# The sum of a Hyena filter's two sides, moved from VectorE to GpSimd

## The chip, the cores and the metric

The kernel runs on one core of a Trainium2 chip. The metric is the device time of one execution in microseconds, the median of the runs that are shown. One further execution was recorded by the hardware profiler; every row below is from that one.

## The reference

The trunk has four layers of one form, `x = x + gate * W_out(mixer(h) * silu(h @ W_gate))`, over two token streams of 512 and 256 tokens with 1024 channels, all in float32. The mixers are RWKV-7, Hyena, a Conformer convolution and RWKV-7 again. The change lies in the Hyena layer, whose mixer is two long convolutions with filters that a small network computes:

```python
def hyena_filters(L, ...):
    ...
    hf = (z @ f_w_out).astype(f32).reshape(L, HYENA_ORDER, 2, WIDTH)
    window = jnp.exp(-t[:, None, None, None] * jnp.abs(f_decay...).reshape(HYENA_ORDER, 2, WIDTH))
    hf = hf * window
    fwd, bwd = hf[:, :, 0], hf[:, :, 1]
    k2 = jnp.concatenate([fwd, jnp.zeros_like(fwd[:1]), jnp.flip(bwd[1:], axis=0)], axis=0)
    k2 = k2 / jnp.sum(jnp.abs(k2), axis=0, keepdims=True)
    return jnp.fft.rfft(k2, axis=0)

def hyena_mixer(...):
    ...
    z = x1 * long_conv(v, K[:, 0], bias[0])
    z = x2 * long_conv(z, K[:, 1], bias[1])
    return (z.astype(h.dtype) * jax.nn.silu(g)) @ w_out
```

Each filter has a forward and a backward side. The transform of the pair needs their sum (its real part) and their difference (its imaginary part).

## The kernel before

The program is written by hand, one instruction stream for each engine, and the engines wait for one another on counting semaphores. Activations stay in SBUF with channels on the partitions. The 1024 channels of the Hyena layer are done in 8 tiles of 128.

The Hyena layer is a software pipeline of 9 passes of `tile(j, ...)`, j from -1 to 7, with a body on each engine. In pass j the convolutions of tile j run ("chain") while the projections and the filter spectra of tile j+1 are made ("nxt"). Pass -1 has only the second part and pass 7 only the first, so filters are made in 8 passes. On VectorE, in the filter part of a pass, the last half of the filter is windowed (`windowed(j, 3, "Fb")`, L1877), two entries are set to zero (L1932), and the step "Fb" is counted on the semaphore `hy_dve`. Then come, in this order:

```python
                    C.mark(v.tensor_tensor(HFS..., hfo[:, :, 0, :], hfo[:, :, 1, :], ALU.add))       # L1935
                    C.mark(v.tensor_tensor(HFD..., hfo[:, :, 0, :], hfo[:, :, 1, :], ALU.subtract))  # L1936
                    at(v, hy_act, HAC, j, "abs")
                    C.mark(v.tensor_tensor(HAS[:, 1, :], HA[:, 4, :], HA[:, 5, :], ALU.add))         # L1938
                    ...
                    v.sem_inc(hy_dve, 1)                                                             # L1942, "sides"
```

`HF` (the windowed filter, 128 x 3072, float32) and `HA` (its absolute values) lie in the buffer BX, `HFS` (the sum of sides) and `HFD` (their difference), 128 x 1536 each, in the buffer BD; the rows show those names. The four adds behind (L1938, L1939, twice L1941) sum the absolute values into `HAS`, for the norm. ScalarE makes `HA` from `HF` (L1351, six instructions) after "Fb", and counts "abs".

TensorE's order in a pass is fixed too: the projections of tile j+1 (`project`, L843) lie between the steps of the chain, the last of them just ahead of the wait for "sides". Then come three batches of `spectrum` (L884), matmuls of 128x256 on HFS and HFD: S (six), D (six), and a last one (four). Between them TensorE waits until ScalarE has copied the banks out (L1301). A float32 matmul counts double in the rows: 6 in the program are 12 rows. VectorE combines the copies in `kernel_side` (L1891 to L1897).

GpSimd (POOL) has no work in this kernel but four memsets of constants at the start.

Of the kernel before, what the change touches and what calls it, by code (L numbers as in the profile page):

```python
# [14 lines left out]
ALU = mybir.AluOpType  # L15
# [4 lines left out]
KT = D // P  # L20
# [88 lines left out]

PER = {"act": {}, "dve": {"mod": 0, "pair": 76, "hy": 188, "cf": 34}}


def trunk_program(nc, a, out, layers=(0, 1, 2, 3)):
# [6 lines left out]
    def sem(name):  # L122
        return ctx.enter_context(nc.semaphore(name))

    with ctx:
# [264 lines left out]
        cfv_ready, cf_tanh, cu_zero, cf_conv, ln_sq = (sem(n) for n in ("cfv_ready", "cf_tanh", "cu_zero", "cf_conv", "ln_sq"))  # L390
        ln_mean, ln_c, ln_t, ln_r, ln_rt, ln_dg, ln_full, ln_j = (sem(n) for n in ("ln_mean", "ln_c", "ln_t", "ln_r", "ln_rt", "ln_dg", "ln_full", "ln_j"))
        hym_ready, hyc_ready, hyd_ready, hyp_ready, hyw_ready = (sem(n) for n in ("hym_ready", "hyc_ready", "hyd_ready", "hyp_ready", "hyw_ready"))
        mlp_full, mlp_arg, mlp_sin = sem("mlp_full"), sem("mlp_arg"), sem("mlp_sin")
        hy_pe, hy_dve, hy_act, hy_u, hy_g = sem("hy_pe"), sem("hy_dve"), sem("hy_act"), sem("hy_u"), sem("hy_g")

# [435 lines left out]
        def pe_hyena(pe, l, product, weights, done):  # L831
            base = plan[(l, "hy")][1]
            def at_(sem_, names, j, name):
                at(pe, sem_, names, j, name)

            def project(j, s, halves=(0, 1)):
                weights((l, "hy"), s, j)
                for h in halves:
                    pe.wait_ge(pj_free[h], j * 4 + (base + s + 1))
                    for k in range(KT):  # L840
                        if j == 0 and s == 0:
                            pe.wait_ge(h_ready, 2 * KT * NRM[l] + h * KT + k + 1)
                        mm = pe.matmul(pj(h), W[:, s, k, :], BH[:, k, tok(h)], start=(k == 0), stop=(k == KT - 1))  # L843
                    mm.then_inc(pj_full[h], 1)

            def skip(j, *names):
                if (j + 1) * len(HPE) + HPE.index(names[0]):
                    pe.wait_ge(hy_pe, (j + 1) * len(HPE) + HPE.index(names[0]))
                for _ in names:
                    pe.sem_inc(hy_pe, 1)  # L850

            def time_major(src):
                for n in range(6):
                    b, o, r = (banks[2], n, src[:, n:LP:4]) if n < 4 else (banks[3], n - 4, src[:, LP + n - 4:T:2])
                    mm = pe.transpose(b[:, o * P:(o + 1) * P], r, ID)
                mm.then_inc(hy_pe, 1)

            def forward():

                for n in (2, 3, 5, 4, 0, 1):  # L860
                    b, o = banks[2 + n // 2], n % 2 * 2 * P
                    for c in range(2):
                        mm = pe.matmul(b[:, o + c * P:o + (c + 1) * P], FWD[:, n * 2 + c, :], HT[:, n, :], start=True, stop=True)
                    if n in (4, 1):
                        mm.then_inc(hy_pe, 1)

            def inverse():

                for n in range(6):
                    o = banks[2][:, n * P:(n + 1) * P] if n < 4 else banks[4][:, (n - 4) * P:(n - 3) * P]  # L870
                    for c in range(2):
                        mm = pe.matmul(o, UP[:, n, c, :], INV[:, n * 2 + c, :], start=(c == 0), stop=(c == 1))
                mm.then_inc(hy_pe, 1)

            def filters(n0):
                for n in range(n0, n0 + 3):
                    rows = H2[n % 2]
                    t = HZ[rows, 1, n:LP:4] if n < 4 else HZ[rows, 1, LP + n - 4:T:2]
                    mm = pe.matmul(banks[5 + n - n0][:, :], t, HFW[rows, :, :], start=True, stop=True)
                mm.then_inc(hy_pe, 1)  # L880

            def spectrum(parts):
                for b, o, n, c, src in parts:
                    mm = pe.matmul(banks[b][:, o * 2 * P:(o + 1) * 2 * P], FWD[:, n * 2 + c, :], src[:, n, :, :], start=True, stop=True)  # L884
                return mm

            def tile(j, par, chain, nxt):
                if chain:
                    at_(hy_dve, HDV, j - 1, "v")
                    at_(hy_act, HAC, j - 1, "i1")  # L890
                    time_major(HX[:, par, 2, :])
                    project(j, 3, (0,))
                    at_(hy_act, HAC, j, "t0")
                    forward()
                    project(j, 3, (1,))
                else:
                    skip(j, "t0", "hi0", "fw0")
                if nxt:
                    project(j + 1, 0, (0,))
                    pe.wait_ge(hyp_ready, j * 32 + 64)  # L900
                    if not chain:
                        pe.wait_ge(mlp_sin, 3)
                        pe.wait_ge(xn_ready, 2 * KT * (NRM[l] + 1))
                    if chain:
                        at_(hy_act, HAC, j - 1, "eL")
                        at_(hy_dve, HDV, j - 1, "rn")
                    filters(0)
                else:
                    skip(j, "Fa")
                if chain:  # L910
                    at_(hy_dve, HDV, j, "u0")
                    inverse()
                else:
                    skip(j, "inv0")
                if nxt:
                    project(j + 1, 0, (1,))
                if chain:
                    at_(hy_dve, HDV, j, "z0")
                    time_major(HX[:, par, 2, :])
                else:  # L920
                    skip(j, "t1")
                if nxt:
                    project(j + 1, 1, (0,))
                if chain:
                    at_(hy_act, HAC, j, "t1")
                    forward()
                else:
                    skip(j, "hi1", "fw1")
                if nxt:
                    project(j + 1, 1, (1,))  # L930
                    at_(hy_dve, HDV, j, "Fa")
                    filters(3)
                    project(j + 1, 2, (0,))
                else:
                    skip(j, "Fb")
                if chain:
                    at_(hy_dve, HDV, j, "u1")
                    inverse()
                else:
                    skip(j, "inv1")  # L940
                if not nxt:
                    return
                project(j + 1, 2, (1,))
                at_(hy_dve, HDV, j, "sides")
                spectrum(((5, 0, 0, 0, HFS), (5, 1, 1, 0, HFS), (6, 0, 2, 0, HFS), (6, 1, 3, 0, HFS), (7, 0, 1, 1, HFS), (7, 1, 3, 1, HFS))).then_inc(hy_pe, 1)
                at_(hy_act, HAC, j, "eS")
                spectrum(((5, 0, 0, 1, HFD), (5, 1, 1, 1, HFD), (6, 0, 2, 1, HFD), (6, 1, 3, 1, HFD), (7, 0, 1, 0, HFD), (7, 1, 3, 0, HFD))).then_inc(hy_pe, 1)
                at_(hy_act, HAC, j, "eD")
                spectrum(((5, 0, 4, 0, HFS), (5, 1, 5, 0, HFS), (6, 0, 4, 1, HFD), (6, 1, 5, 1, HFD)))
                for b in range(2):  # L950
                    for o in range(2):
                        for side in range(2):
                            mm = pe.matmul(banks[7][:, (b * 2 + o) * 2:(b * 2 + o + 1) * 2], HAS[:, b, (o * 2 + side) * P:(o * 2 + side + 1) * P], MEAN[:, 0:2],
                                           start=(side == 0), stop=(side == 1))
                mm.then_inc(hy_pe, 1)

            pe.wait_ge(hyc_ready, 16 * len(HY_CONST))
            tile(-1, 1, False, True)
            for i in range(0, KT // 2 - 1):
                for par in range(2):  # L960
                    tile(i * 2 + par, par, True, True)
            tile(KT - 2, 0, True, True)
            tile(KT - 1, 1, True, False)

# [847 lines left out]
        def dve_hyena(v, C, l):  # L1812
# [86 lines left out]
            def tile(j, par, chain, nxt):  # L1899
# [28 lines left out]
                if nxt:  # L1928
# [3 lines left out]
                        t = C.mark(v.memset(hf[0:1, n, :, 1, :], 0.0))  # L1932
                    C.wait(t)
                    v.sem_inc(hy_dve, 1)
                    C.mark(v.tensor_tensor(HFS.rearrange("p n o c -> p (n o) c"), hfo[:, :, 0, :], hfo[:, :, 1, :], ALU.add))  # L1935
                    C.mark(v.tensor_tensor(HFD.rearrange("p n o c -> p (n o) c"), hfo[:, :, 0, :], hfo[:, :, 1, :], ALU.subtract))  # L1936
                    at(v, hy_act, HAC, j, "abs")
                    C.mark(v.tensor_tensor(HAS[:, 1, :], HA[:, 4, :], HA[:, 5, :], ALU.add))  # L1938
# [33 lines left out]
                    tile(i * 2 + par, par, True, True)  # L1972
            tile(KT - 2, 0, True, True)
            tile(KT - 1, 1, True, False)

        @block.vector
        def _(v):
# [239 lines left out]
```

## Time and profile before

| | |
|---|---|
| median of 3 runs | 3971.61 us (3970.16 to 3988.41) |
| the profiled execution | 3973.26 us, of which the span is 3971.5 us |
| TensorE busy | 3442.5 us, 87% of the span |
| VectorE busy | 2095.4 us, 53% |
| ScalarE busy | 1155.9 us, 29% |
| GpSimd busy | 0.2 us |
| passes of the Hyena layer that make filters | 8, from about 1494 to 2067 us of the span |

A busy share is a mean over stages with different limits. Whether an instruction costs time is read from the waits in its own stage.

### The profile page before, as it was taken

To read this page: it belongs to the slowest core of one execution; us is meant where nothing else is said; L and a number is where in the kernel's file an instruction comes from. 1 tells how busy PE (TensorE), PEld (TensorE's weight loads), DVE (VectorE), ACT (ScalarE), POOL (GpSimd) and SP (SyncE) were. 2 spreads that over 40 slices of the span, in tenths; PEclk is the share of its full clock that TensorE was granted. 3 is DMA by queue.
4 is the path that set the end of the run, shared out by engine and by line. 5 is a ranking of instruction groups with operands and counts; after the bars stand their busy time and mean duration, and the time that the engine had idled before them with its cause. 6 is when DMAs were issued, how large, how long until landed. Compare 5 with 4: busy or idle time off the path is not lost. (4 is left out here: it accounts for less than half of the span.)

```text
span 3971.5 us, 97319 instructions
## 1 busy us (share of the span) xinstructions
PE 3442.5 (87%) x41860; PEld 2486.1 (63%) x41860; DVE 2095.4 (53%) x4085; ACT 1155.9 (29%) x2840; POOL 0.2 (0%) x4
## 2 busy tenths in 40 slices
PE   5998889888989799899887999489888888888978
PEld 4566766766776656566555555355667666766665
DVE  2454554454454336777772599624545554554442
ACT  3132333333333233333321211221333332333330
POOL 0000000000000000000000000000000000000000
PEclk9999999989899899999998999599999999999989
DMA  5111111111120231101102111020100000000003
GB/s 181 39 56 41 62 34 46 57 40 46 51 67 23 71 107 43 32 33 32 43 27 75 54 50 56 14 93 32 36 13 14 15 19 13 14 15 19 16 17 109
DMA packets 65856, 179.31 MB, mean 45 GB/s; under 512 B 9104, under 2 KB 22544, under 8 KB 65424
## 3 DMA queue, kind: packets, MB, share of 16 engines
q1 hardware_dynamic: 53472, 144.02, 11.0%
q10 hardware_dynamic: 11952, 29.04, 2.0%
q8 instruction: 331, 5.42, 0.5%
q14 instruction: 101, 0.83, 0.1%
HBM read 157.30 MB, written 15.73 MB: 44 GB/s over the span
## 5 line engine op out<-in xcount | busy, mean ns | idle before, releaser
L1722 DVE SCALAR_TENSOR_TENSOR RBF<-bank,ID 128x256 bf16<-128x256 f32 x480 | 192.8, 421 | 419.6 <-PE bank L635 410.7
L978 PE MATMUL bank<-BY,W 128*128 128x384 f32 x1024 | 346.1, 498 | 39.8 <-DVEq L1788 27.1
L843 PE MATMUL bank<-BH,W 128*128 128x384 f32 x1024 | 342.2, 489 | 3.9 <-ACT HX L1278 3.3
L978 PEld LDWEIGHTS bank<-BY,W 128*128 128x128 f32 x1024 | 197.0, 195 | 174.1 <-DVEq L1788 28.2
L843 PEld LDWEIGHTS bank<-BH,W 128*128 128x128 f32 x1024 | 191.3, 191 | 134.2 <-issue 13.8
L1079 PE MATMUL bank<-BH,W 128*128 128x384 f32 x768 | 250.4, 487 | 0.3 <-ACT BH L1429 0.3
L978 PE MATMUL bank<-BZ,W 128*128 128x384 f32 x640 | 213.1, 497 | 17.7 <-DVE BZ L2049 17.7
L1768 DVE SCALAR_TENSOR_TENSOR CACC<-CU,CV,CACC 128x798 f32<-128x798 f32 x232 | 224.1, 1041 | 0.0
L796 PE MATMUL bank<-BD,W 128*128 128x384 f32 x512 | 205.2, 524 | 12.6 <-DVEq L1584 12.6
L1079 PEld LDWEIGHTS bank<-BH,W 128*128 128x128 f32 x768 | 145.6, 190 | 104.6 <-ACT BH L1429 3.5
L755 PE MATMUL bank<-BH,W 128*128 128x384 f32 x512 | 208.6, 537 | 1.2 <-ACTq L1450 1.2
L978 PEld LDWEIGHTS bank<-BZ,W 128*128 128x128 f32 x640 | 124.3, 195 | 106.5 <-issue 17.9
L755 PE MATMUL bank<-BX,W 128*128 128x384 f32 x512 | 187.7, 501 | 0.0
L635 PE MATMUL bank<-LN,Z 64*64 64x64 f32 x4608 | 162.4, 219 | 11.7 <-DVE Z L1732 7.6
L589 PE MATMUL bank<-AR,BK 64*64 64x128 f32 x1536 | 131.4, 340 | 47.1 <-DVE BK L1697 47.1
L635 PEld LDWEIGHTS bank<-LN,Z 64*64 64x64 f32 x4608 | 147.3, 135 | 24.6 <-issue 15.2
L589 PEld LDWEIGHTS bank<-AR,BK 64*64 64x64 f32 x1536 | 119.4, 178 | 58.1 <-DVE BK L1697 53.3
L576 PE MATMUL bank<-BK,AR 64*64 64x64 f32 x1536 | 65.7, 245 | 94.3 <-DVE MOD L1613 63.8
L1732 DVE TENSOR_TENSOR Z<-Z,bank 128x256 f32<-128x256 f32 x288 | 109.3, 416 | 47.6 <-PE bank L645 45.1
L1193 ACT COPY RHS<-bank 128x128 f32<-128x128 f32 x192 | 51.0, 266 | 286.4 <-PE bank L690 198.5
L1128 ACT ACTIVATE SQ<-BX 128x384 f32<-128x384 f32 x64 | 33.5, 523 | 344.4 <-DVE BX L1521 344.4
L645 PE MATMUL bank<-ZB,RBF 64*64 64x64 bf16 x3840 | 119.7, 195 | 15.0 <-DVE RBF L1722 12.1
(294 smaller groups left out, 6496.2 us busy)
## 6 DMA issues: line engine op xcount, KB each, us to landing
W<-in_mod_w SPq DMA_DIRECT2D x96, 512.0 KB, 3.6
W<-in_rw_w_in SPq DMA_DIRECT2D x68, 512.0 KB, 3.6
W<-in_hy_w_in SPq DMA_DIRECT2D x32, 512.0 KB, 4.1
x_scratch<-BX ACTq DMA_DIRECT2D x32, 384.0 KB, 4.4
W<-in_cf_w_in SPq DMA_DIRECT2D x24, 512.0 KB, 3.5
W<-in_rw_w_out SPq DMA_DIRECT2D x16, 512.0 KB, 4.3
W<-in_hy_w_out SPq DMA_DIRECT2D x8, 512.0 KB, 3.8
W<-in_cf_w_out SPq DMA_DIRECT2D x8, 512.0 KB, 4.1
```

Source lines behind the costliest of these rows:

```text
L576: mm = pe.matmul(SC[1 - d][rows, c * CH:(c + 1) * CH], AR[rows, p, d, c, 0, :], BK[rows, d, c, 0, :], start=True, stop=True)
L589: mm = pe.matmul(PJ[d][rows, c * P:(c + 1) * P], BK[rows, d, c, 1, :], AR[rows, p, d, c, :, :], start=True, stop=True)
L635: mm = pe.matmul(NB[d][rows, c * CH:(c + 1) * CH], lhs, rhs, start=True, stop=True)
L645: mm = pe.matmul(NB[d][rows, GT + c * CH:GT + (c + 1) * CH], RBF[rows, d, c, :], ZB[rows, d, c, :], start=True, stop=True)
L755: mm = pe.matmul(pj(h), W[:, s, k, :], src[:, k, tok(h)], start=(k == 0), stop=(k == KT - 1))
L796: mm = pe.matmul((SQB, YB)[h][:, 0:HALF], W[:, 2, k, :], BD[:, k, tok(h)], start=(k == 0), stop=(k == KT - 1))
L843: mm = pe.matmul(pj(h), W[:, s, k, :], BH[:, k, tok(h)], start=(k == 0), stop=(k == KT - 1))
L978: mm = pe.matmul(pj(h), lhs(k), rhs(k, h), start=(k == 0), stop=(k == nk - 1))
L1079: mm = pe.matmul(CB[s][h][:, 0:HALF], W[:, s, k, :], BH[:, k, tok(h)], start=(k == 0), stop=(k == KT - 1))
L1722: v.scalar_tensor_tensor(RBF[:, d, :, :], xout(d), -1.0, bc(ID2[:, 1 if r < NBF else 0, :], GC), ALU.mult, ALU.add).then_inc(ir_ready, 1)
L1732: v.tensor_tensor(z, z, uout(d), ALU.add).then_inc(z_ready, 1)
L1768: ins = v.scalar_tensor_tensor(dst, src, w, dst, ALU.mult, ALU.add)
```

## The change

VectorE's addition into HFS is taken out of the pass, and a new block on GpSimd makes the same addition: it waits for "Fb" of each pass, adds, and counts a new semaphore `hfs_ready`. TensorE waits for that semaphore as well as for "sides" before the batch S. The count of VectorE's marks in two passes goes from 188 to 186.

```diff
-PER = {"act": {}, "dve": {"mod": 0, "pair": 76, "hy": 188, "cf": 34}}
+PER = {"act": {}, "dve": {"mod": 0, "pair": 76, "hy": 186, "cf": 34}}
...
+        hfs_ready = sem("hfs_ready")
...
                 at_(hy_dve, HDV, j, "sides")
+                pe.wait_ge(hfs_ready, j + 2)
                 spectrum(((5, 0, 0, 0, HFS), ...
...
                     v.sem_inc(hy_dve, 1)
-                    C.mark(v.tensor_tensor(HFS.rearrange("p n o c -> p (n o) c"), hfo[:, :, 0, :], hfo[:, :, 1, :], ALU.add))
                     C.mark(v.tensor_tensor(HFD.rearrange("p n o c -> p (n o) c"), hfo[:, :, 0, :], hfo[:, :, 1, :], ALU.subtract))
                     at(v, hy_act, HAC, j, "abs")
...
+        @block.gpsimd
+        def _(g):
+            hfo = HF.rearrange("p n (o s c) -> p (n o) s c", o=2, s=2)
+            for j in range(-1, KT - 1):
+                at(g, hy_dve, HDV, j, "Fb")
+                g.tensor_tensor(HFS.rearrange("p n o c -> p (n o) c"), hfo[:, :, 0, :], hfo[:, :, 1, :], ALU.add).then_inc(hfs_ready, 1)
```

On VectorE the place is between the zeroing of two entries and the sums of absolute values. Before, in the second of the 8 passes:

```order
L1932 MEMSET BX 1x2x128 [waits dve_step]
L1932 MEMSET BX 1x2x128
L79 REGISTER_ALU
L1935 TENSOR_TENSOR BD<-BX 128x1536 [waits dve_step]
L1936 TENSOR_TENSOR BD<-BX 128x1536
L401 REGISTER_ALU
L1938 TENSOR_TENSOR HAS<-BX 128x512 [waits hy_act]
L1939 TENSOR_TENSOR HAS<-BX 128x512
```

And now:

```order
L1934 MEMSET BX 1x2x128 [waits dve_step]
L1934 MEMSET BX 1x2x128
L79 REGISTER_ALU
L1937 TENSOR_TENSOR BD<-BX 128x1536 [waits dve_step]
L402 REGISTER_ALU
L1939 TENSOR_TENSOR HAS<-BX 128x512 [waits hy_act]
L1940 TENSOR_TENSOR HAS<-BX 128x512
```

One of the two additions of 1536 columns is gone, and the sums of absolute values, which wait for ScalarE's step "abs" (hy_act), stand directly behind the one that is left.

GpSimd's whole program after the change is this:

```order
L2217 ISA
L2217 MEMSET const-float32-0.0 128x1
L2217 MEMSET const-float32-1.0 128x1
L2217 MEMSET const-bfloat16-1.0 128x1
L2217 MEMSET const-uint8-127 128x1
L1977 UNCONDITIONAL_BRANCH [waits barrier_Pool_Activation_PE_DVE_SP_gather]
L1982 ISA
L1982 TENSOR_TENSOR BD<-BX 128x1536 [waits hy_dve] x8
```

The addition is its only work, once in each of 8 passes, behind one wait for VectorE's count.

On TensorE the place is the start of the batch S, with the last projection ahead of it and the batch D behind. Now it reads:

```order
L844 MATMUL bank<-BH,W 128x384 x7
L885 MATMUL bank<-BD,FWD 128x256 [waits hfs_ready,hy_dve]
L885 MATMUL bank<-BD,FWD 128x256 x5
L885 MATMUL bank<-BD,FWD 128x256 [waits hy_act]
L885 MATMUL bank<-BD,FWD 128x256 x5
```

Nothing moved there; the first matmul of S, which waited for hy_dve alone, now waits for both counts.

## Rows read from the trace of the kernel before

**Rows 1.** The page's first part: busy us, share of the span, instructions.

```profile
PE 3442.5 (87%) x41860; PEld 2486.1 (63%) x41860; DVE 2095.4 (53%) x4085; ACT 1155.9 (29%) x2840; POOL 0.2 (0%) x4
```

**Rows 2.** TensorE's waits, 1490 to 2100 us: releaser, us in total, times, longest.

```profile
PE bank L884 <- ACT BX L1301: 26.4, 16, 1.7
PE bank L884 <- DVEq L1942: 25.4, 8, 3.4
```

**Rows 3.** Timeline of one pass, VectorE: start, us, engine, line [idle before <- releaser].

```profile
1586.23 0.54 DVE L1932 MEMSET BX<- 1x256 f32 x2
1586.92 1.76 DVE L1935 TENSOR_TENSOR BD<-BX 128x1536 f32<-128x1536 f32 x1
1588.60 1.75 DVE L1936 TENSOR_TENSOR BD<-BX 128x1536 f32<-128x1536 f32 x1
1590.27 0.68 DVE L1938 TENSOR_TENSOR HAS<-BX 128x512 f32<-128x512 f32 x1
...
1591.59 1.42 DVE L1941 TENSOR_TENSOR HAS<-HAS,BX 128x512 f32<-128x512 f32 x2
...
1596.82 2.33 DVE L1824 SCALAR_TENSOR_TENSOR HX<-HU,HV,HX 128x512 f32<-128x512 f32 x4 [0.40 <-DVE BY L1950]
1599.27 0.69 DVE L1891 TENSOR_TENSOR HG<-BX 128x512 f32<-128x512 f32 x1
```

**Rows 4.** The same pass, ScalarE.

```profile
1586.87 3.23 ACT L1351 ACTIVATE BX<-BX 128x512 f32<-128x512 f32 x6 [0.80 <-DVEq L1934]
```

**Rows 5.** The same pass, TensorE: the batches S, D and the last.

```profile
1593.12 4.49 PE L884 MATMUL bank<-BD,FWD 128*128 128x256 f32 x12 [3.38 <-DVEq L1942]
1599.26 2.86 PE L884 MATMUL bank<-BD,FWD 128*128 128x256 f32 x12 [1.65 <-ACT BX L1301]
1603.77 1.99 PE L884 MATMUL bank<-BD,FWD 128*128 128x256 f32 x8 [1.65 <-ACT BX L1301]
```

**Rows 6.** The two additions over all passes: ns min/median/max, first and last start.

```profile
L1935 DVE TENSOR_TENSOR BD<-BX x8: 1758/1759/1761, 1509.2 to 2042.9; 128x1536 f32<-128x1536 f32 x8
L1936 DVE TENSOR_TENSOR BD<-BX x8: 1749/1751/1754, 1510.9 to 2044.6; 128x1536 f32<-128x1536 f32 x8
```

**Rows 7.** Timeline of the first pass (j = -1).

```profile
1509.20 1.76 DVE L1935 TENSOR_TENSOR BD<-BX 128x1536 f32<-128x1536 f32 x1
1511.26 3.22 ACT L1351 ACTIVATE BX<-BX 128x512 f32<-128x512 f32 x6
1514.52 0.69 DVE L1938 TENSOR_TENSOR HAS<-BX 128x512 f32<-128x512 f32 x1 [1.89 <-ACT BX L1351]
```

**Rows 8.** GpSimd's timeline, first and last of its four instructions.

```profile
0.24 0.10 POOL L2209 MEMSET const-float32-0.0<- 128x1 f32 x1 [0.24 <-issue]
...
0.34 0.10 POOL L2209 MEMSET const-uint8-127<- 128x1 uint8 x1
```

**Rows 9.** Windows around S: stretch, length, busy us (count) by engine, granted clock, DMA.

```profile
1589.80:1593.10 3.30, 0.00 (x0) 0.00 (x0) 3.14 (x5) 1.29 (x4) 0.00 (x0) 0.99 0.46 159
1594.00:1595.00 1.00, 1.00 (x4) 0.73 (x4) 0.96 (x2) 0.00 (x0) 0.00 (x0) 0.50 0.00 0
1596.50:1597.00 0.50, 0.50 (x3) 0.44 (x3) 0.18 (x1) 0.00 (x0) 0.00 (x0) 1.00 0.00 0
```

**Rows 10.** The batch S in the other seven passes.

```profile
1517.37 4.54 PE L884 MATMUL bank<-BD,FWD 128*128 128x256 f32 x12 [1.93 <-DVEq L1942]
1668.81 5.49 PE L884 MATMUL bank<-BD,FWD 128*128 128x256 f32 x12 [3.38 <-DVEq L1942]
1745.49 4.40 PE L884 MATMUL bank<-BD,FWD 128*128 128x256 f32 x12 [3.38 <-DVEq L1942]
1821.09 4.54 PE L884 MATMUL bank<-BD,FWD 128*128 128x256 f32 x12 [3.39 <-DVEq L1942]
1896.84 4.52 PE L884 MATMUL bank<-BD,FWD 128*128 128x256 f32 x12 [3.39 <-DVEq L1942]
1972.56 5.49 PE L884 MATMUL bank<-BD,FWD 128*128 128x256 f32 x12 [3.38 <-DVEq L1942]
2049.07 4.19 PE L884 MATMUL bank<-BD,FWD 128*128 128x256 f32 x12 [3.21 <-DVEq L1942]
```

**Rows 11.** Timeline of TensorE: a batch of 24 after little and after much idling.

```profile
1581.73 2.84 PE L872 MATMUL bank<-INV,UP 128*128 128x128 f32 x24
2083.99 4.84 PE L872 MATMUL bank<-INV,UP 128*128 128x128 f32 x24 [7.08 <-DVEq L1861]
```

## The prediction

> **What bounds the kernel now.** I read the shares first: TensorE is busy for 87% of the span, VectorE for 53%, GpSimd for nothing [rows 1]. So an instruction taken from VectorE is worth time only where TensorE stands still for it. The table of TensorE's waits in the Hyena layer tells where that is: 25.4 us in 8 waits for VectorE's step "sides", and 26.4 us in 16 waits for ScalarE's copies [rows 2]. The first of these is the place of the change, at most 3.4 us a pass.
>
> The timeline of one pass shows what lies inside that wait. TensorE stands still for 3.38 us and starts the batch S at 1593.12 [rows 5]. VectorE meanwhile makes the sum of sides from 1586.92, the difference from 1588.60, then four sums of absolute values from 1590.27 [rows 3]; the last of them ends at 1591.59 + 1.42 = 1593.01, and S starts 0.11 later. In this stretch VectorE has no gap: it is what S waits for.
>
> But a second chain runs alongside. ScalarE makes the absolute values from 1586.87, in 3.23 us, so until 1590.10 [rows 4]. VectorE takes them up at 1590.27, 0.17 us after they were ready. That 0.17 us is all the slack there is between the two chains.
>
> **What is removed.** The sum of sides takes 1.76 us, the same in all 8 passes [rows 6]; the difference starts 1.68 us after it, since they overlap a little. Read from VectorE alone, the change would bring S forward by 1.68 us in each pass. It cannot: without the sum, the difference would run from 1586.92 to 1588.67, and VectorE would then stand still until the absolute values come. In the first pass, where ScalarE is late, the hand-over can be measured: absolute values end at 1511.26 + 3.22 = 1514.48, VectorE goes on at 1514.52, 0.04 later [rows 7]. So in the others the four sums would start at 1590.10 + 0.04 = 1590.14 in place of 1590.27, and S is brought forward by 0.13 us. In the first pass nothing is gained, VectorE waits there already. Seven passes by 0.13 us make 0.9 us: that is the whole gain if GpSimd's work costs nothing. What is late next is ScalarE.
>
> **What is added.** GpSimd's addition starts with "Fb", as ScalarE's absolute values do. No row shows GpSimd at such work: its four memsets of 128x1 take 0.10 us each [rows 8]. From below I take VectorE's 1.76 us for the same addition [rows 6], since nothing suggests that GpSimd adds faster. The nearest row for a slower engine is ScalarE's: it goes once over the same 3072 columns of HF, one after the other, in 3.23 us [rows 4], and an adder that takes in its two operands of 1536 columns in turn has that same count to read. I take 3.23 us, and twice that, 6.46 us, as the upper end, for an engine that needs two of ScalarE's steps a column. The Trainium skill (GPSIMD Engine Reference, section on side-by-side cycle accounting) gives 4497 ns for an addition of 2048 float32 columns; scaled to 1536 that is 3.37 us, an estimate of mine from that page, and no run here shows it yet.
>
> Alone, such an addition is hidden: from 1586.87 until S starts at 1593.12 there are 6.2 us, which hides 3.23 us with 3 us over. TensorE's second wait then costs nothing, since both counts are waited for by one matmul. The new ISA instruction at the start of GpSimd's stream lies in front of its first wait, which is not released before 1509 us [rows 7].
>
> **The question is whether VectorE keeps its speed meanwhile.** If the two engines can work on SBUF operands at once, the cover holds. If one stands still while the other works, the addition has only changed the engine that names it: it is still in line, and longer. Then, from 1586.92, the difference (1.75) and GpSimd's addition (3.23) come one after the other, in whichever order, and the four sums start after 1.75 + 3.23 = 4.98 us, not after 1590.27 - 1586.92 = 3.35 us as now. S is 1.63 us later. In the first pass there is room: the four sums start 1514.52 - 1509.20 = 5.32 us after the pair began [rows 7], more than 4.98, so nothing is lost there. Seven passes by 1.63 make **11.4 us**.
>
> All that S is late is passed on: D waits for the copies of S, the last batch for those of D (1.65 us each time) [rows 5], and VectorE's work behind "sides", which ends at 1596.82 + 2.33 = 1599.15, just ahead of its use of the copies at 1599.27 [rows 3], shifts with it. Nothing in the pass gives the time back.
>
> The rows bear on the question only from one side: ScalarE and VectorE read HF at the same time, from 1586.92 on, and both keep their usual times [rows 3, 4]. So two readers of one buffer don't collide as such. No row shows GpSimd beside VectorE. The Trainium skill (SBUF — State Buffer, section on who interferes with whom) speaks against the change: a VectorE instruction with two SBUF inputs and a GpSimd instruction that reads SBUF contend for a shared read interface, and the second to issue fully blocks. By that rule and the other page's 3.37 us the sum would be 7 x (1.75 + 3.37 - 3.35) = 12.4 us slower; without the rule, 0.9 us faster. All five VectorE instructions in this stretch have two SBUF inputs, and no run here has shown the rule.
>
> **The clock.** The wait before S costs more than its length. The granted clock is 0.99 while TensorE idles, 0.50 in most of S, and 1.00 again towards its end [rows 9]. S takes 4.19 to 5.49 us over the eight passes, mean (4.49 + 4.54 + 5.49 + 4.40 + 4.54 + 4.52 + 5.49 + 4.19) / 8 = 4.71 [rows 5, 10], while D, the same 12 rows at full clock, takes 2.86 [rows 5]: 1.85 us lost on average, between 1.33 and 2.63. After a much longer idle stretch, 7.08 us, a batch of 24 takes 4.84 in place of 2.84 us [rows 11]: 2.00 lost. So a wait that grows from 3.4 to 5.0 us costs about 2.00 - 1.85 = 0.15 us more a pass, 7 x 0.15 = 1.1 us. For the bounds all passes may fall to either end: 8 x (1.33 - 1.85) = -4.2 us, 8 x (2.63 - 1.85) = +6.2 us. A wait of 1.93 us, in the first pass, already cost as much (4.54) [rows 10], so shortening the 3.38 us by 0.13 us doesn't rescue the clock.
>
> **The sum.** One after the other: 11.4 + 1.1 = 12.5 us on the profiled execution's own 3973.26, which stands 1.65 us above the median of the runs. On the median: 3971.6 + 12.5 = **3984 us**, 0.3% slower. What a measurement of this kernel can tell from no change is about 0.5%, 19.9 us; this stays below it.
>
> **The rivals.**
> 1. Side by side (chance 0.28). VectorE isn't slowed, S comes 0.13 us earlier in seven passes: 3971.6 - 0.9 = 3970.7 us, not slower. For it speaks that ScalarE and VectorE share the buffer without loss. It decides as soon as GpSimd's addition needs less than 6.2 us and delays none of VectorE's five.
> 2. One after the other, and GpSimd slower than ScalarE's pass (chance 0.14). At 4.85 us, the middle between 3.23 and 6.46, the four sums start 6.60 us after the pair began: 3.25 late in seven passes, 1.28 in the first, 24.0 us together: 3995.6 us. At 6.46 us it is 7 x 4.86 + 2.89 = 36.9 us, 4008.5. The bound of 19.9 us is passed where 7 x (d - 1.60) + (d - 3.57) = 19.9, at d = 4.33 us. That GpSimd needs more than one step a column speaks for it; no row speaks against.
> 3. The change does what its words suggest (chance 0.03): 1.68 us off each of seven passes, 3971.6 - 11.8 = 3960 us. Against it stands ScalarE's end at 1590.10 [rows 4]; it would need the absolute values to become faster too.
>
> My forecast has the remaining 0.55. That it is more likely than side by side is a choice: the rows leave both open, and what lies between them, a VectorE that is slowed for part of the addition, is nearer to the forecast in sign.
>
> **How the numbers follow.** The forecast's own range runs from 3984 - 1.1 - 4.2 = 3979 to 3984 - 1.1 + 6.2 = 3989. The range reaches down to side by side with the clock's lower end, 3970.7 - 4.2 = 3967, and up to 3994, which takes in the nearer half of the second rival. Slower by over 0.5% holds only the part of rival 2 beyond 4.33 us and some of the forecast's upper tail: 0.14. Faster by over 0.5% would need more than rival 3: 0.02. The rest, 0.84, is no measurable change.
>
> **What the changed kernel's profile would show.** Right: GpSimd's addition at 3 to 3.6 us, not overlapping VectorE's difference, or overlapping one that takes 5 us in place of 1.75; the sums of absolute values from about 1.6 us later in the pass; TensorE's 8 waits before S at about 25.4 + 11.4 = 37 us. Side by side: VectorE's five instructions at their old durations, an idle of some 1.4 us on VectorE released by ScalarE's L1351, and the waits before S at about 24.5 us. Wrong in another way: TensorE released by GpSimd and not by "sides" would mean an addition of over 6 us, or one that begins only after the sums; then both forecast and first rival fall.

## The result and the profile after

| | before | after |
|---|---|---|
| median of 22 runs each | 3974.45 us (3969.07 to 3988.41) | 3989.57 us (3978.29 to 3999.97) |
| ratio of after to before | | 1.0032, interval 1.0022 to 1.0041 |
| the profiled execution | 3973.26 us | 3991.11 us, span 3989.3 |

The kernel became slower by 0.32%; on 3974.45 us that is 12.7 us, between 8.7 and 16.3 (the two medians lie 15.1 us apart, inside that interval). The forecast was 12.5 us.

The timeline of the second filter pass of the changed kernel, engine by engine, answers to [rows 3 to 5]. Where a bracket names DVEq, a count made by VectorE ended the wait. VectorE:

```profile
1590.52 0.55 DVE L1934 MEMSET BX<- 1x256 f32 x2
1591.22 5.05 DVE L1937 TENSOR_TENSOR BD<-BX 128x1536 f32<-128x1536 f32 x1
1596.20 0.68 DVE L1939 TENSOR_TENSOR HAS<-BX 128x512 f32<-128x512 f32 x1
```

GpSimd, ScalarE, TensorE:

```profile
1591.21 3.45 POOL L1982 TENSOR_TENSOR BD<-BX 128x1536 f32<-128x1536 f32 x1 [74.29 <-DVEq L1936]
1591.16 3.23 ACT L1353 ACTIVATE BX<-BX 128x512 f32<-128x512 f32 x6 [0.81 <-DVEq L1936]
1599.04 5.33 PE L885 MATMUL bank<-BD,FWD 128*128 128x256 f32 x12 [5.01 <-DVEq L1943]
```

GpSimd and VectorE begin within 0.01 us of each other. GpSimd needs 3.45 us for the sum, and VectorE's difference, 1.75 us before, now takes 5.05: GpSimd's whole duration and 1.60 more. ScalarE, which reads the same HF in the same microseconds, keeps its 3.23 us. The sums of absolute values start 1596.20 - 1591.22 = 4.98 us after the pair began, where before they started 3.35 us after the sum of sides, and TensorE's wait grows from 3.38 to 5.01.

All eight passes are alike in this. The two lines (ns min/median/max, first and last start):

```profile
L1982 POOL TENSOR_TENSOR BD<-BX x8: 3441/3447/3453, 1513.5 to 2060.8; 128x1536 f32<-128x1536 f32 x8
L1937 DVE TENSOR_TENSOR BD<-BX x8: 5045/5054/5055, 1513.5 to 2060.8; 128x1536 f32<-128x1536 f32 x8
```

TensorE's waits in the Hyena layer, beside [rows 2] (releaser, us in total, times, longest):

```profile
PE bank L885 <- DVEq L1943: 36.8, 8, 5.0
PE bank L885 <- ACT BX L1303: 26.4, 16, 1.7
```

The wait for "sides" went from 25.4 to 36.8 us, by 11.4; the wait for ScalarE's copies did not move. The groups of instructions by line give the matmuls' own time (busy, mean ns of one | idle before them), first of the kernel before, then of the changed one:

```profile
L884 PE MATMUL bank<-BD,FWD 128*128 128x256 f32 x256 | 76.5, 458 | 51.9 <-ACT BX L1301 26.4 <-DVEq L1942 25.4
```

```profile
L885 PE MATMUL bank<-BD,FWD 128*128 128x256 f32 x256 | 80.5, 476 | 63.3 <-DVEq L1943 36.8 <-ACT BX L1303 26.4
```

The same 256 rows take 4.0 us more. Together 15.4 us in this execution, which agrees with the measured 8.7 to 16.3. From the first sum of sides to the start of the last S the changed kernel takes 15.2 us more (539.9 us before, 555.1 after), so nearly all of it is passed on. Its whole span is 17.8 us longer, but 4.3 us of that lie ahead of the first sum of sides (1509.20 before, 1513.48 after), where nothing was changed, so they are variation between executions; so are about 2 us that it is shorter behind the last S.

One more row is worth a look, the page's shares of the changed kernel:

```profile
PE 3444.5 (86%) x41860; PEld 2492.3 (62%) x41860; DVE 2108.2 (53%) x4077; ACT 1155.8 (29%) x2840; POOL 27.8 (1%) x12
```

VectorE has 8 additions fewer (4085 to 4077 instructions) and yet is busy for 12.8 us more than in [rows 1]. Here an instruction that stands still counts as busy; only its duration, beside that of the same form elsewhere, tells.

### The profile page after: what moved, and what is told of

Its sections match the earlier page's. It is cut to its first block and busy times, and to the rows that moved or that the text cites. A ratio compares the mean times of both kernels' runs of the same rounds, so it can differ in the third digit from the quotient of the medians.

```text
span 3989.3 us, 97329 instructions
## 1 busy us (share of the span) xinstructions
PE 3444.5 (86%) x41860; PEld 2492.3 (62%) x41860; DVE 2108.2 (53%) x4077; ACT 1155.8 (29%) x2840; POOL 27.8 (1%) x12
## 5 line engine op out<-in xcount | busy, mean ns | idle before, releaser
L844 PE MATMUL bank<-BH,W 128*128 128x384 f32 x1024 | 342.0, 489 | 3.9 <-ACT HX L1280 3.3
L1081 PE MATMUL bank<-BH,W 128*128 128x384 f32 x768 | 250.4, 487 | 0.3 <-ACT BH L1431 0.3
L797 PE MATMUL bank<-BD,W 128*128 128x384 f32 x512 | 207.6, 530 | 12.6 <-DVEq L1586 12.6
L756 PE MATMUL bank<-BH,W 128*128 128x384 f32 x512 | 199.4, 517 | 1.2 <-ACTq L1452 1.2
L636 PEld LDWEIGHTS bank<-LN,Z 64*64 64x64 f32 x4608 | 148.2, 135 | 24.7 <-issue 15.2
L885 PE MATMUL bank<-BD,FWD 128*128 128x256 f32 x256 | 80.5, 476 | 63.3 <-DVEq L1943 36.8
L646 PE MATMUL bank<-ZB,RBF 64*64 64x64 bf16 x3840 | 121.2, 197 | 15.2 <-DVE RBF L1724 12.0
```

Of the source, the lines that this page charges most:

```text
L636: mm = pe.matmul(NB[d][rows, c * CH:(c + 1) * CH], lhs, rhs, start=True, stop=True)
L646: mm = pe.matmul(NB[d][rows, GT + c * CH:GT + (c + 1) * CH], RBF[rows, d, c, :], ZB[rows, d, c, :], start=True, stop=True)
L756: mm = pe.matmul(pj(h), W[:, s, k, :], src[:, k, tok(h)], start=(k == 0), stop=(k == KT - 1))
L797: mm = pe.matmul((SQB, YB)[h][:, 0:HALF], W[:, 2, k, :], BD[:, k, tok(h)], start=(k == 0), stop=(k == KT - 1))
L1081: mm = pe.matmul(CB[s][h][:, 0:HALF], W[:, s, k, :], BH[:, k, tok(h)], start=(k == 0), stop=(k == KT - 1))
```

## The experiments

The theory after the result: GpSimd's reading of SBUF and a VectorE instruction with two operands in SBUF exclude each other. The first rival: they clash over HF, which both read, and other data would do no harm. The second: any GpSimd work slows VectorE. Four kernels test the conditions, each with the kernel before as its base, VectorE keeping all its work, and a GpSimd instruction beside it whose result is not used. The kernel before was run again beside all of them: its median was 3977.51 us with the first four kernels and 3975.43 us with the last four. A difference in microseconds is the ratio taken on that median; each kernel has 4 to 12 runs.

**Other data.**

```diff
+            v.wait_ge(gp_done, KT - 1)
             tile(KT - 2, 0, True, True)
...
+        @block.gpsimd
+        def _(g):
+            out = BY[:, 6:8, :].rearrange("p k (n c) -> p (k n) c", c=P)
+            for j in range(-1, KT - 2):
+                at(g, hy_dve, HDV, j, "Fb")
...
+                g.tensor_tensor(out, FWD[:, :, :], INV[:, :, :], ALU.add).then_inc(gp_done, 1)
```

> The kernel before, with VectorE making both sum and difference as it did, and beside them a GpSimd addition of the same size (128x1536) of two constant tensors (FWD and INV) into rows of BY that are not in use yet; it starts at Fb in the first 7 passes and nothing waits for it. Theory (the two engines exclude each other where both read two SBUF operands, whatever the data): VectorE's sum takes about 3.45 + 1.6 = 5.05 us in place of 1.76 in those passes, its difference keeps 1.75, S comes 3.45 us later in six passes and 1.5 in the first: 22 us slower, with the clock's share 22 to 27, about 3996 to 4002. Rival (they clash over HF, which both read): VectorE's durations stay, no change within 2 us.

Measured: 4003.34 us, ratio 1.0059, interval 1.0039 to 1.0079, so 23.5 us slower. The second pass, GpSimd and VectorE:

```profile
1597.77 3.46 POOL L1985 TENSOR_TENSOR BY<-FWD,INV 128x1536 f32<-128x1536 f32 x1 [75.60 <-DVEq L1935]
1597.79 5.07 DVE L1936 TENSOR_TENSOR BD<-BX 128x1536 f32<-128x1536 f32 x1
1602.77 1.75 DVE L1937 TENSOR_TENSOR BD<-BX 128x1536 f32<-128x1536 f32 x1
```

No tensor is shared, and the instruction that starts beside GpSimd's still takes 5.07 us; the next one, when GpSimd is done, has its old 1.75. The waits before S are 46.7 us, 21.3 more than before. VectorE does wait once for GpSimd's count, ahead of pass 6, but the last addition is long done by then and the wait costs nothing in the trace. The rival of the shared data falls.

**Writing only.** The same with `g.memset(out, 0.0)`.

> As the run on other data, but GpSimd's instruction only writes: a memset of the same 128x1536 columns. Theory (it is the reading that excludes): VectorE's sum stays at 1.76 us, no change within 2 us. Rival (any GpSimd work on SBUF, or the write port, blocks VectorE): the sum is longer by the memset's duration, which may be 1.3 to 3.4 us, and the kernel is 8 to 25 us slower.

Measured: 3976.9 us, ratio 1.0001, interval 0.9992 to 1.0011. The memset's timeline row, and VectorE's sum over all passes:

```profile
1582.54 1.38 POOL L1985 MEMSET BY<- 128x1536 f32 x1 [76.35 <-DVEq L1935]
L1936 DVE TENSOR_TENSOR BD<-BX x8: 1759/1759/1760, 1504.8 to 2037.5; 128x1536 f32<-128x1536 f32 x8
```

GpSimd writes 1536 columns in 1.38 us beside VectorE's sum, and the sum keeps 1.76 us. GpSimd at work is harmless here as long as it only writes; the waits before S are 25.6 us, 25.4 before.

**One operand.** The same with `g.tensor_copy(out, FWD[:, :, :])`.

> As the run on other data, but GpSimd's instruction is a copy of 128x1536 columns with one operand. Theory (any read of SBUF by GpSimd excludes a VectorE instruction with two SBUF inputs): VectorE's sum is longer by the copy's own duration d, taken to be 1.3 to 3.4 us, and the kernel slower by about 6 d, 8 to 22 us. Rival (only GpSimd's two-operand form excludes): 1.76 us as before, no change.

Measured: 3990.74 us, ratio 1.0032, interval 1.0017 to 1.0048, so 12.7 us slower (6.8 to 19). Second pass:

```profile
1594.38 1.47 POOL L1985 COPY BY<-FWD 128x1536 f32<-128x1536 f32 x1 [76.28 <-DVEq L1935]
1594.41 3.05 DVE L1936 TENSOR_TENSOR BD<-BX 128x1536 f32<-128x1536 f32 x1
```

The copy takes 1.47 us, and VectorE's sum 1.47 + 1.58 = 3.05. One operand is enough; the price is close to GpSimd's duration. The waits before S rose to 33.3 us, by 7.9, close to six passes of the 1.3 us by which the sum grew; the matmuls of the three batches took 2.5 us more as well (79.0 against 76.5).

**Beside operands in PSUM.** An addition of half the size, started after the step "z0": `at(g, hy_dve, HDV, j, "z0")` and `out[:, 0:6, :]`, `FWD[:, 0:6, :]`, `INV[:, 0:6, :]`.

> As the run on other data, but the GpSimd addition is of half the size (128x768, about 1.75 us) and starts after the step z0, where VectorE multiplies three banks of PSUM with HF in windowed (1.89 us together, one operand in SBUF, one in PSUM). Theory (only VectorE instructions with two SBUF inputs are excluded): the three keep 0.68 us each, GpSimd's addition runs beside them, no change within 2 us. Rival (VectorE stands still beside any GpSimd addition): the first of the three takes about 2.4 us.

Measured: 3976.51 us, ratio 0.999, interval 0.998 to 0.9999. That ends just below 1, so no loss; a gain of 0.1% isn't explained by the trace, whose waits before S are 25.6 us, 25.4 before. Second pass:

```profile
1563.75 1.82 POOL L1985 TENSOR_TENSOR BY<-FWD,INV 128x768 f32<-128x768 f32 x1 [77.02 <-DVEq L1914]
1563.93 1.89 DVE L1878 TENSOR_TENSOR BX<-bank,BX 128x512 f32<-128x512 f32 x3 [0.31 <-DVE HX L1869]
```

GpSimd reads two operands for 1.82 us, VectorE works through the same stretch with one operand in a bank of PSUM and one in SBUF, and needs the 1.89 us that it needed before. So a VectorE instruction that takes one of its two operands from PSUM is not held up, and the rival that any GpSimd reading slows VectorE falls too. A VectorE instruction with a single operand, in SBUF, was not tried.

The Trainium skill (SBUF — State Buffer, section on who interferes with whom) says just this of the read interface that the two engines share: a VectorE instruction with two SBUF inputs contends with a GpSimd instruction that reads SBUF, not with one that only writes, and the later one blocks entirely. The four runs agree, with 5.07, 1.76, 3.05 and 1.89 us. In the passes shown VectorE is the later one, by 0.02 us in the first run; that GpSimd stands still when it comes second, no run here shows.

**Who is first.** The changed kernel, with GpSimd's sum released by VectorE's difference.

```diff
-                    C.mark(v.tensor_tensor(HFD..., ALU.subtract))
+                    v.tensor_tensor(HFD..., ALU.subtract).then_inc(hfd_ready, 1)
...
-                at(g, hy_dve, HDV, j, "Fb")
+                g.wait_ge(hfd_ready, j + 2)
                 g.tensor_tensor(HFS..., ALU.add).then_inc(hfs_ready, 1)
...
                 at_(hy_act, HAC, j, "eS")
+                pe.wait_ge(hfd_ready, j + 2)
```

> The changed kernel, but GpSimd's sum starts only when VectorE's difference is done. Theory (what counts is the sum of the two, not who is first): the difference takes 1.75 us again, the first sum of absolute values, which ScalarE would let start 1.4 us later, stands still until GpSimd ends, and S starts within 0.2 us of the changed kernel's time in its pass: about 12.7 us slower than before. Rival (the loss is a matter of order): VectorE keeps its durations and the kernel is within 2 us of the kernel before.

Measured: 3993.96 us, ratio 1.0048, interval 1.0033 to 1.0063, so 19.1 us slower (13.1 to 25), which overlaps the changed kernel's 1.0022 to 1.0041. Second pass, GpSimd, VectorE and TensorE:

```profile
1586.85 3.43 POOL L1983 TENSOR_TENSOR BD<-BX 128x1536 f32<-128x1536 f32 x1 [74.14 <-DVE BD L1938]
1585.01 1.76 DVE L1938 TENSOR_TENSOR BD<-BX 128x1536 f32<-128x1536 f32 x1
1588.22 2.61 DVE L1940 TENSOR_TENSOR HAS<-BX 128x512 f32<-128x512 f32 x1 [1.45 <-ACT BX L1354]
1592.99 5.49 PE L885 MATMUL bank<-BD,FWD 128*128 128x256 f32 x12 [5.18 <-DVEq L1944]
```

Now the difference is quick, VectorE stands idle for 1.45 us until ScalarE has the absolute values, and the next instruction takes 2.61 us in place of 0.68. GpSimd ends at 1586.85 + 3.43 = 1590.28, and that instruction at 1590.83, 0.55 later: it did nearly all of its own 0.68 us behind GpSimd, so beside GpSimd it stood still, or nearly so. S waits 5.18 us, 5.01 in the changed kernel, within the 0.2 us of the forecast: the loss doesn't go away with the other order. The 12.7 us that were expected lie just below the interval. In the trace the waits before S are 38.0 us and the matmuls 81.6, so 12.6 and 5.1 more than before, where the changed kernel has 11.4 and 4.0.

**What the sum is worth on VectorE.** The kernel before without L1935.

```diff
-                    C.mark(v.tensor_tensor(HFS..., ALU.add))
```

> The kernel before with the sum of sides left out altogether: nobody makes it, HFS keeps what was there. It shows what taking the addition from VectorE is worth if GpSimd's share costs nothing. Theory (ScalarE's absolute values are late next): VectorE stands still for 1.4 us after the difference, released by ScalarE, S comes 0.13 us earlier in seven passes, 0.9 us in all: no measurable change. Rival (VectorE's 1.68 us a pass come through): 11.8 us faster, ratio 0.997.

Measured: 3973.58 us, ratio 0.9997, interval 0.9985 to 1.0009. Second pass, VectorE and TensorE:

```profile
1583.88 1.76 DVE L1935 TENSOR_TENSOR BD<-BX 128x1536 f32<-128x1536 f32 x1
1587.08 0.69 DVE L1937 TENSOR_TENSOR HAS<-BX 128x512 f32<-128x512 f32 x1 [1.45 <-ACT BX L1351]
1589.94 4.44 PE L884 MATMUL bank<-BD,FWD 128*128 128x256 f32 x12 [3.27 <-DVEq L1941]
```

Nobody makes the sum here, so S works on what was left in HFS. The freed time has turned into 1.45 us of idling, released by ScalarE, and the wait before S is 3.27 in place of 3.38 us. Over all passes it fell from 25.4 to 24.6 us. Taking the addition from VectorE for nothing is worth 0.8 us of waiting, as worked out; the 11.8 us of the third rival were never there, and the interval excludes them.

**A version that is faster than both.** S reads the sum alone, so it need not wait for the absolute values. VectorE does everything; the semaphores change.

```diff
-                    C.mark(v.tensor_tensor(HFS..., ALU.add))
-                    C.mark(v.tensor_tensor(HFD..., ALU.subtract))
+                    v.tensor_tensor(HFS..., ALU.add).then_inc(hfs_ready, 1)
+                    v.tensor_tensor(HFD..., ALU.subtract).then_inc(hfd_ready, 1)
...
-                at_(hy_dve, HDV, j, "sides")
+                pe.wait_ge(hfs_ready, j + 2)
                 spectrum(... S ...)
                 at_(hy_act, HAC, j, "eS")
+                pe.wait_ge(hfd_ready, j + 2)
                 spectrum(... D ...)
                 at_(hy_act, HAC, j, "eD")
+                at_(hy_dve, HDV, j, "sides")
...
+                at(act, hy_dve, HDV, j, "sides")
                 raw(j, "S", ...)
```

> The kernel before, VectorE doing all the work, but S waits for the sum alone, D for the difference, and the last batch for the step sides; ScalarE waits for sides before it copies S out, since its copy overwrites the absolute values. Theory (S stands behind work that it doesn't need): the sum is ready about 1 us before TensorE ends the projection, so the wait of 3.4 us and the clock's fall before S go; S ends by 1592.7 in the pass shown, the copies run from 1593.0 to 1594.6, and D starts 4.6 us earlier than its 1599.26: 8 x 4.6 = 37 us faster, about 0.9%. Rival (VectorE, without a gap up to its use of the copies at 1599.27, then ends the pass): less than half of it, under 18 us.

Measured: 3942.33 us, ratio 0.9917, interval 0.9903 to 0.9931: 33 us faster than before (27 to 39). Second pass, TensorE and ScalarE's copy of S:

```profile
1593.19 2.75 PE L885 MATMUL bank<-BD,FWD 128*128 128x256 f32 x12
1598.42 2.86 PE L885 MATMUL bank<-BD,FWD 128*128 128x256 f32 x12 [2.48 <-ACT BX L1304]
1596.81 1.56 ACT L1304 COPY BX<-bank 128x512 f32<-128x512 f32 x3 [2.08 <-DVEq L1946]
```

S starts without a wait and runs at full clock (granted clock 1.00 in it), 2.75 us in place of 4.49. D waits 2.48 us, since ScalarE's copy of S goes over the absolute values and stands behind "sides" (L1946). Over the layer the group reads:

```profile
L885 PE MATMUL bank<-BD,FWD 128*128 128x256 f32 x256 | 64.0, 400 | 32.1 <-ACT BX L1304 32.1
```

Waiting fell from 51.9 to 32.1 us, the matmuls from 76.5 to 64.0: 19.8 + 12.5 = 32.3 us, close to the measured gain. The expectation had 37, from 4.6 us a pass; in the second pass D starts 5.23 us after the projection's end, where it was 9.52 before, so 4.3 us earlier, and in two of the eight passes D ran at a lower clock, 4.46 and 4.45 us. The rival's less than 18 falls: VectorE's later work does not take the gain back. But VectorE still sets when D starts, since "sides" releases the copy.

**The early S, and GpSimd's difference.** Here GpSimd's work is off the way to S: it makes HFD, released by VectorE's sum (`g.wait_ge(hfs_ready, j + 2)`).

> As the early S, but GpSimd makes the difference, started by VectorE's sum. Theory (exclusion): the difference takes 3.45 us on GpSimd, VectorE's first sum of absolute values stands still until it ends, sides is 1.9 us later than with the early S in seven passes, and so are the copies and D: 13 us slower than the early S, still faster than the kernel before. Rival (it hides now that S doesn't wait for it): same as the early S within 2 us.

Measured: 3963.39 us, ratio to before 0.9969, interval 0.9957 to 0.998. Faster than before, but 21 us slower than the early S without GpSimd. Second pass, VectorE and TensorE:

```profile
1584.53 2.63 DVE L1941 TENSOR_TENSOR HAS<-BX 128x512 f32<-128x512 f32 x1 [1.45 <-ACT BX L1354]
1591.00 4.54 PE L885 MATMUL bank<-BD,FWD 128*128 128x256 f32 x12 [4.29 <-ACT BX L1304]
```

The first sum of absolute values is held for 2.63 us, and D's wait grows from 2.48 to 4.29. My 13 us were too few because the clock came down as well after the longer waits: D takes 4.54 us at a granted clock of 0.62 in this pass, 2.86 at 1.00 with the early S. Over the layer the waits are 44.7 and the matmuls 73.6 us, 12.6 and 9.6 more than with the early S; the first number is the 13 us, the second the part that I left out.

## Why the prediction was right, step by step

**What is removed.** Right: with no other change, the removal gains 0.8 us of waits, where 0.9 was worked out, because ScalarE's absolute values are late next.

**Whether GpSimd's addition is hidden.** Alone it would have been: 3.45 us, against 6.2 us of cover, and TensorE's second wait, for `hfs_ready`, never releases S. The forecast's choice, one engine after the other, holds in each of the 8 passes. The rows of before could not decide it; the runs on other data, with one operand, with none and beside PSUM show for these float32 forms under which conditions it holds.

**The size.** The worked-out lateness was 1.63 us a pass, and the trace has 5.01 - 3.38 = 1.63; the sum over the waits, 11.4 us, came out to the digit. That is partly luck. GpSimd took 3.45 us and not the 3.23 borrowed from ScalarE. But VectorE's difference ended 1.60 us after GpSimd, not its 1.75, and the next instruction started 0.07 us ahead of that end, as it did before; the sum had counted 1.75 in full. Two errors of 0.22 us met, and the two together still made 4.98 us from start to start. The estimate of 3.37 us from the Trainium skill (GPSIMD Engine Reference, section on side-by-side cycle accounting) was nearer to GpSimd's 3.45. In the first pass nothing was lost: VectorE waits for ScalarE there in the changed kernel as well, and S starts after a wait of 1.93 us as before. The forecast time, 3984 us, is 5.6 us under the measured 3989.57, which lies just above the forecast's own 3979 to 3989 and inside the whole range: 2.8 us of that come from the median of before, 3971.61 in 3 runs and 3974.45 in 22, and the clock's term went the same way.

**The clock.** This term was mis-sized. I had 0.15 us a pass, 1.1 in all, because I took the 2.00 us lost after 7.08 us of idling, in another batch, for the loss after any longer wait. S took 4.0 us more over the eight passes: in five of them 5.49 us, which is 2.63 more than D's 2.86, and twice the 2.75 that S takes at full clock in the early S. Two windows of the changed kernel, the wait before S and S itself (length, busy by engine, granted clock, DMA):

```profile
1594.03:1599.04 5.01, 0.00 (x1) 0.00 (x1) 4.83 (x5) 1.35 (x4) 0.62 (x1) 0.82 0.31 105
1599.04:1604.37 5.33, 5.33 (x12) 3.87 (x12) 4.54 (x6) 0.00 (x0) 0.00 (x0) 0.53 0.00 0
```

The clock is 0.53, almost the lower of its two levels (1.2 of 2.4 GHz), over the whole of S, 5.33 us, where the wait of 3.38 us in [rows 5] was followed by an S of 4.49. And the run on other data shows that this does not simply grow with the wait:

```profile
1600.58:1607.29 6.71, 0.00 (x1) 0.01 (x1) 6.53 (x6) 1.37 (x4) 0.66 (x1) 0.71 0.26 78
1607.29:1611.58 4.29, 4.29 (x12) 3.24 (x12) 3.53 (x4) 0.00 (x0) 0.00 (x0) 0.66 0.00 0
```

After a wait of 6.71 us more of the low clock fell into the wait (mean 0.71) and less into S (0.66, 4.29 us); its matmuls took 76.9 us in all, only 0.4 more than before. The other traces tell what lies between. The 256 rows took 79.0 us with waits of 4.69 in the middle passes (one operand), 80.5 with 5.01 (the changed kernel) and 81.6 with 5.18 (the run on who is first, where S took 5.49 us at clock 0.50 in seven passes). In the kernels that left the wait at 3.3 to 3.4 us (writing only, beside PSUM, no sum) they took 75.5 to 76.7. So for waits of about 5 us the term was 4.0 and 5.1 us, beyond this scatter, toward the upper end of the bounds of -4.2 to +6.2 us, which held. What sets the moment at which the clock falls was not tried and stays open. Each of these is one execution; the measured 8.7 to 16.3 us allows for 11.4 with or without the 4.0.

**The rivals.** Side by side would have shown VectorE's old durations and 24.5 us of waits; the trace has 5.05 us and 36.8. The second rival had GpSimd slower than ScalarE's 3.23 us, with 4.85 as its middle; at 3.45 it stayed near the forecast and well below the 4.33 us that would have passed 0.5%. The third rival's 1.68 us a pass did not come through even where nobody made the sum.

## What to carry to other kernels

An idle GpSimd is no free helper for VectorE: wherever it read SBUF beside a VectorE instruction with two SBUF operands, that instruction was done only after it, so look at what VectorE does in those microseconds, not at how busy GpSimd is. Beside VectorE instructions that take an operand from PSUM such work cost nothing. Where VectorE would have waited anyway, as in the changed kernel's first pass, it cost nothing either. And before moving work off the engine that a wait names, look at what the waiting instruction really reads: here S needed neither the difference nor the sums of absolute values, and releasing it at the sum was worth 33 us.

## What the runs showed that I had not expected

GpSimd's costs of 128x1536 float32 columns: 1.38 us for a memset, 1.47 for a copy, 3.45 for an addition of two operands, so the addition takes more than twice as long as the copy; VectorE's addition takes 1.76. The blocked VectorE instruction is recorded as running, from its issue, so no wait is put down to it: the exclusion stands in the durations alone, as in the 5.05 us of the changed kernel's difference.
